# Differential attention's output product: one float product against three products of rounded operands

## What was changed

- `vt` becomes a rounded tensor, and `at` has one beside it in the same memory, `at_hi`; ScalarE writes the high parts into them with the same two copies as before (lines 1175 and 1185). `at_lo` and `vt_lo` are new.
- VectorE makes the low parts from PSUM: `turned_low(i)` subtracts `at_hi` from bank 7, four times a head with 128, 256, 384 and 512 columns, and `values_low()` subtracts `vt` from banks 2 and 3, 1024 columns, once a head. `turned_low(i - 1)` stands between `maxi(2i)` and `combine(i)`, `values_low()` behind `maxi(5)`, and `turned_low(3)` behind `combine(3)`.
- The bank 7 and banks 2 and 3 are given back by VectorE now, not by ScalarE: `turn` and the output product wait for `turned_low`, and `values_low` adds to `drained[1]`.
- The output product is 24 matmuls of rounded operands a head, not 8 of floats.
- One piece of the gate wave moves from between `turn(2)` and `turn(3)` to ahead of `scores(5)`: `fill(4)` and `fill(5)` change places.

```diff
@@ buffers
-        vt = sb("vt", [P, QB, 256], F32, t2)
+        vt = sb("vt", [P, QB, 256], F32R, t2)
         pr = sb("pr", [P, 2, S], F32, t2)
+        over_at = ExitStack()
+        at_hi = sb("at_hi", [P, QB, S], F32R, over_at)
+        over_at.close()
         at = sb("at", [P, QB, S], F32, t2)
+        at_lo = sb("at_lo", [P, QB, S], F32R, t2)
+        vt_lo = sb("vt_lo", [P, QB, 256], F32R, t2)
@@ TensorE
                     def turn(i):
                         pe.wait_ge(s("weights1"), 4 * it + i + 1)
                         if i:
-                            pe.wait_ge(s("turned_out1"), 4 * it + i)
+                            pe.wait_ge(s("turned_low"), 4 * it + i)
...
                     scores(4)
-                    fill(4)
+                    fill(5)
                     scores(5)
                     turn(1)
                     scores(6)
                     fill(3)
                     scores(7)
                     turn(2)
-                    fill(5)
+                    fill(4)
                     turn(3)
                     fill(2)
-                    pe.wait_ge(s("turned_out1"), 4 * it + 4)
+                    pe.wait_ge(s("turned_low"), 4 * it + 4)
                     for f in range(2):
                         for j in range(QB):
-                            mm = pe.matmul(psum[:, 6 + f, j * P:S], vt[:, j, f * P:(f + 1) * P], at[:, j, j * P:S],
-                                           start=j == 0, stop=j == QB - 1)
+                            dst, values = psum[:, 6 + f, j * P:S], slice(f * P, (f + 1) * P)
+                            pe.matmul(dst, vt[:, j, values], at_hi[:, j, j * P:S], start=j == 0, stop=False)
+                            pe.matmul(dst, vt[:, j, values], at_lo[:, j, j * P:S], start=False, stop=False)
+                            mm = pe.matmul(dst, vt_lo[:, j, values], at_hi[:, j, j * P:S], start=False, stop=j == QB - 1)
@@ ScalarE
-                        act.activation(at[:, 0:i + 1, i * P:(i + 1) * P],
+                        act.activation(at_hi[:, 0:i + 1, i * P:(i + 1) * P],
...
                             act.activation(vt[:, :, :], bank(2, 2).rearrange("p a (b n) -> p (a b) n", b=2), ACT.Copy)\
-                               .then_inc(drained[1], 2)
+                               .then_inc(s("turned_out1"), 1)
@@ VectorE
+                    def turned_low(i):
+                        dve.wait_ge(s("turned_out1"), 5 * it + i + 1 + min(i, 1))
+                        dve.tensor_tensor(at_lo[:, 0:i + 1, i * P:(i + 1) * P],
+                                          psum[:, 7, 0:(i + 1) * P].rearrange("p (j n) -> p j n", n=P),
+                                          at_hi[:, 0:i + 1, i * P:(i + 1) * P].bitcast(F32), ALU.subtract).then_inc(s("turned_low"), 1)
+
+                    def values_low():
+                        dve.wait_ge(s("turned_out1"), 5 * it + 2)
+                        dve.tensor_tensor(vt_lo[:, :, :], bank(2, 2).rearrange("p a (b n) -> p (a b) n", b=2),
+                                          vt[:, :, :].bitcast(F32), ALU.subtract).then_inc(drained[1], 2)
...
                     for i in range(QB):
                         if i < QB - 1:
                             maxi(2 * i + 2)
+                        if i:
+                            turned_low(i - 1)
                         combine(i)
                         if i < QB - 1:
                             maxi(2 * i + 3)
+                        if i == 1:
+                            values_low()
+                    turned_low(QB - 1)
```

## The computation

```python
def one_block(args):
    qi, ci = args
    sc = jnp.einsum('bhcqd,bhckd->bhcqk', qi, k).astype(jnp.float32) * scale
    mask = ci[:, None] >= chunk_ids[None, :]
    p = jax.nn.softmax(jnp.where(mask, sc, neg), axis=-1)
    a = p[:, :, 0] - lam * p[:, :, 1]
    return jnp.einsum('bhqk,bhkv->bhqv', a.astype(v.dtype), v)
```

## Baseline

| | |
|---|---|
| median of 3 runs | 3339.67 us (3337.3 to 3341.39) |
| the profiled execution | 3340.5 us, of which the span is 3338.3 us |
| TensorE (PE) busy | 3279.5 us, 98% of the span |
| GpSimd (POOL) busy | 2081.9 us, 62% |
| VectorE (DVE) busy | 1533.2 us, 46% |
| ScalarE (ACT) busy | 956.5 us, 29% |
| TensorE's granted clock, mean | 0.996 of full |

### One profiled run, no edit

How to read it: one execution, slowest core, us unless ns; L and a number is a source line. 1 busy time by engine, 2 the same in 40 slices (tenths; PEclk the granted TensorE clock), 3 DMA queues, 4 the chain that set the end, 5 groups by cost and what they waited for, 6 DMA issues and landing times.

```text
span 3338.3 us, 49306 instructions
## 1 busy us (share of the span) xinstructions
PE 3279.5 (98%) x16876; PEld 2712.3 (81%) x16876; DVE 1533.2 (46%) x2856; ACT 956.5 (29%) x1919; POOL 2081.9 (62%) x2080
## 2 busy tenths in 40 slices
PE   8999999999999999999999999999999999999997
PEld 6888788887888788887888778888888877788886
DVE  6445531106444531107674753443476656434425
ACT  3223211003223211104232541443133335324421
POOL 6656677766656577766557556554866566475555
PEclk9999999999999999999999999999999999999999
DMA  4212122222212222222122212212222222121221
GB/s 143 92 67 75 67 101 101 89 100 89 89 64 75 76 101 88 101 101 102 64 88 87 78 66 99 76 64 76 89 92 78 74 101 76 64 95 70 77 70 69
DMA packets 40834, 281.45 MB, mean 84 GB/s; under 512 B 4864, under 2 KB 5376, under 8 KB 7520
## 3 DMA queue, kind: packets, MB, share of 16 engines
q1 hardware_dynamic: 39680, 277.96, 23.5%
q10 hardware_dynamic: 992, 1.31, 0.1%
HBM read 277.16 MB, written 2.10 MB: 84 GB/s over the span
## 4 chain that ended last, share of the span: by engine, by line
PE 88%; DVE 7%; issue 2%; ACT 2%; POOL 0%; DMA 0%; DVEq 0%; ACTq 0%; SPq 0%; POOLq 0%
PE banks L449 21%; PE banks L451 21%; PE banks L450 21%; PE banks L727 2%; PE banks L725 2%; PE banks L726 2%; PE banks L492 2%; PE banks L493 2%; PE banks L494 2%; PE banks L1024 1%; PE banks L1009 1%; PE banks L697 1%; PE banks L918 1%; PE banks L945 1%; PE banks L998 1%
## 5 line engine op out<-in xcount | busy, mean ns | idle before, releaser
L410 POOL TENSOR_SCALAR whi<-raw 128x512 fp32r<-128x512 f32 x1036 | 717.4, 701 | 1216.4 <-PE banks L451 1021.8
L415 POOL TENSOR_TENSOR wlo<-raw,whi 128x512 fp32r<-128x512 f32 x1036 | 1403.5, 1365 | 0.0
L449 PE MATMUL banks<-xhi,whi 128*128 128x512 f32 x2832 | 1126.7, 398 | 20.1 <-POOLq L402 10.2
L451 PE MATMUL banks<-xhi,wlo 128*128 128x512 f32 x2832 | 1105.0, 390 | 0.0
L450 PE MATMUL banks<-xlo,whi 128*128 128x512 f32 x2832 | 1104.3, 390 | 0.0
L449 PEld LDWEIGHTS banks<-xhi,whi 128*128 128x128 f32 x2832 | 532.8, 188 | 145.1 <-issue 23.6
L451 PEld LDWEIGHTS banks<-xhi,wlo 128*128 128x128 f32 x2832 | 532.3, 188 | 113.7
L450 PEld LDWEIGHTS banks<-xlo,whi 128*128 128x128 f32 x2832 | 533.1, 188 | 108.5 <-issue 1.9
L449 PE MATMUL banks<-yhi,whi 128*128 128x512 f32 x544 | 212.9, 391 | 4.6 <-DVE ylo L1829 2.9
L451 PE MATMUL banks<-yhi,wlo 128*128 128x512 f32 x544 | 211.8, 389 | 0.0
L450 PE MATMUL banks<-ylo,whi 128*128 128x512 f32 x544 | 211.7, 389 | 0.0
(11 more groups left out here) (289 smaller groups left out, 4257.7 us busy)
## 6 DMA issues: line engine op xcount, KB each, us to landing
raw<-weights SPq DMA_DIRECT2D x258, 1024.0 KB, 4.8
x<-x_in SPq DMA_DIRECT2D x4, 512.0 KB, 7.6
raw<-weights SPq DMA_DIRECT2D x4, 512.0 KB, 8.3
out<-merged SPq DMA_DIRECT2D x1, 2048.0 KB, 6.3
rot<-const SPq DMA_DIRECT2D x1, 512.0 KB, 10.3
rot<-const ACTq DMA_DIRECT2D x1, 512.0 KB, 3.7
wide_mask<-const ACTq DMA_DIRECT2D x1, 384.0 KB, 4.5
wide_mask<-const SPq DMA_DIRECT2D x1, 256.0 KB, 10.5
```

What stands on the lines that cost most here:

```text
L410: pool.tensor_scalar(whi[p][:, w], raw[p][:, w], 1.0, 1.0, ALU.mult, ALU.mult).then_inc(s("hi_written"), 1)
L415: return pool.tensor_tensor(wlo[p][:, w], raw[p][:, w], whi[p][:, w].bitcast(F32), ALU.subtract)
L449: pe.matmul(dst, whi[p][:, w], hi[:, k, :], start=start and i == 0, stop=False)
L451: mm = pe.matmul(dst, wlo[p][:, w], hi[:, k, :], start=False, stop=stop and last_k)
```

## Forecast, written ahead of the run

TensorE's queue, busy 98% of the span, bounds the kernel. 0.77 + 0.22 - 0.49 = +0.50 us a head, +4.0 in eight, gives 3344 us; main case 3341 to 3345.5 (chance 0.62), range 3338 to 3349.

## Timing with the edit

The edit hardly moved the run time (+0.3%).

| | before | changed |
|---|---|---|
| median, first comparison (6 runs each) | 3338.49 us | 3348.66 us (3344.9 to 3352.61), ratio 1.003 [1.002, 1.004] |
| median, repeated, both on one chip (33 and 11 runs) | 3340.94 us | 3347.7 us (3343.39 to 3349.82), ratio 1.0019 [1.001, 1.0028] |
| the profiled execution | 3340.5 us, span 3338.3 | 3346.42 us, span 3344.3 |

The account below looks back on a forecast made before the run.

Parts of the forecast that it names:

- The product: Output product as 24 rounded matmuls, narrow ones at 0.116 us: 3.83 us against 4.32, 0.49 us less a head.
- under 0.1 apart: Sign in the output product: narrow matmuls starting closer than this would show their price of 0.116 us wrong.
- The moved piece: `fill(5)` ahead of `scores(5)`: 0.685 us more there, the 0.37 wait at `turn(1)` goes, all that follows comes 0.31 later.
- Steps 3 and 4: `turn(2)` 0.77 us later by VectorE's chain; then `turn(2)` to `turn(3)` 3.98 us as before, TensorE losing 0.9 at `turn(3)`.
- VectorE late at `turn(2)`: Two new subtractions between `maxi(5)` and `combine(2)`: a chain of 4.12 us, `turn(2)` 0.77 us later, 0.46 of it standing still.
- `turn(2)` to `turn(3)`: In each head: 3.98 us as before, with `turned_low(2)` and `maxi(7)` hidden by ScalarE's two exponentials.
- `turn(3)` to the product: Copy, hand-overs and `turned_low(3)` ahead of the output product: 2.10 us against 1.88, 0.22 us more a head.
- Rival B: `values_low` slowed while GpSimd splits a wave: 0.57 more at `turn(2)`, +1.07 a head, 3348 to 3349 us; chance 0.15.
- Rival A: VectorE not late at `turn(2)` (+0.04 a head), or narrow matmuls cost their columns; both -0.31; 3337 to 3340 us; chance 0.17.
- Rival C: Rounded type not taken at the faster rate in the output product: 8.7 us more, near 3412 us; chance 0.02.
- the sum: Whole kernel: 0.77 + 0.22 - 0.49 = +0.50 us a head, +4.0 in eight, giving 3344 us, +0.12%.
- Free: ScalarE's copies, `drained[1]` raised some 5 us later and GpSimd's splits were taken to cost nothing.

Follow-up runs that it names:

- the product alone: Kernel before with only the output product changed to 24 rounded matmuls, all of high parts, no subtractions; 3337.89 against 3341.23 us, ratio 0.9992 [0.9983, 1.0001].

## Looking back

### Why the prediction was nearly right, and where it fell short

1. **The product: confirmed when alone, 0.10 short in the change.** -0.49 was predicted, and alone it gives -0.51. Its first matmul behind a wait starts the next only 0.33 later (174.88 to 175.21), so in the changed kernel it takes 3.93, not 3.83, and gives -0.39. The narrow matmuls start 0.06, 0.11 and 0.11 apart (178.47 to 178.75), and 0.097 in the mean with the product alone. By the prediction's own sign ("under 0.1 apart") its price of 0.116 is wrong. The total came right because the wide matmul behind them lasts 0.28 and not 0.228 (176.84 to 177.12). The trace before had both (between the first and the last of the earlier trace rows):

```profile
2073.03 0.28 PE L999 MATMUL banks<-fox_even 128*128 128x128 f32 x1
2073.15 0.39 PE L998 MATMUL banks<-fox_even 128*128 128x384 f32 x1
2073.38 0.34 PE L999 MATMUL banks<-fox_even 128*128 128x384 f32 x1
```

The narrow ones take 0.06 and 0.12 there, and the first wide one behind them 0.23, the second 0.17; the prediction took 0.174 for both.
2. **The moved piece: the wait at `turn(1)` went, as said.** But the text stopped at "the 0.37 at `turn(1)` goes". The piece put back is worth 0.68 a head: the move gave 0.37 at `turn(1)`, and starting `maxi(5)` a piece later made `turn(1)` to `turn(2)` 0.36 longer (4.42 against 4.06 with the piece back). At `turn(3)`, which has a piece less ahead of it, nothing came back, as ScalarE's chain sets 4.04 there in both (4.00 in the first head alone with the piece back). Steps 3 and 4 had these numbers one by one, but none of them set the move against its absence; the prediction could have said that the change's loss *is* the move.
3. **VectorE late at `turn(2)`: confirmed.** `values_low` 1.22 (1.23 said), `turned_low(1)` 0.42 (0.42), the chain from `maxi(5)`'s start to `turn(2)` 4.06 (4.12 + 0.06 said; the two reads of the maxima, 0.05 each in the sum, take no time of their own). `turn(2)` is late by 0.65 where 0.77 was forecast: `scores(5)` starts a piece of 0.685 later, and from there it is 5.06 (163.71 to 168.77) against 5.09. The overlap of some 0.09 between instructions was needed to get this.
4. **`turn(2)` to `turn(3)`: 4.04 for 3.98.** 0.05 of the 0.06 lies between `turn(2)` and ScalarE's copy (0.58 for 0.53); the chain behind it is the same. That `turned_low(2)` is hidden there holds only while nothing else stands behind `maxi(7)`: with `values_low` there it was 4.21.
5. **`turn(3)` to the product: confirmed**, 2.07 for 2.10. ScalarE's copy starts at 173.50, 0.69 after `turn(3)`, as before.

The head's +0.51 for +0.50 is closer than its terms are. `turn(2)` was late by 0.65 for 0.77, `turn(2)` to `turn(3)` took 0.06 for 0, `turn(3)` to the product 0.19 for 0.22, and the product gave 0.39 for 0.49. The errors, -0.12, +0.06, -0.03 and +0.10, cancel. That is luck.

Rival B (the values' subtraction slowed by GpSimd) is refuted under its own condition. It started at 165.25, while GpSimd ran two splits from 163.70 to 166.38, and took 1.22:

```profile
163.70 2.68 POOL L420 TENSOR_TENSOR wlo<-raw,whi 128x512 fp32r<-128x512 f32 x2
```

With `values_low` behind `maxi(7)` it ran at 168.58, while GpSimd stood idle from 165.54 to 178.89, and took 1.22 as well. The Trainium skill ("GPSIMD Engine Reference", Specifications) has contention with VectorE only for instructions with two inputs in SBUF or in a two-port mode. The trace agrees: this one reads PSUM on one side, and takes 1.22 us beside GpSimd and without it. Rival A's first half (VectorE not late) is refuted by the idle time ahead of `turn(2)` (0.24 by the profile; 0.40 by the distance from `scores(6)`). Its second half holds in part: 0.097 for 0.116, a third of the way to 0.057, but nothing of it reached the total. Rival C is refuted by the product alone.

**The step that failed is the sum**, with the paragraph "Free" ahead of it: it took eight heads for the whole, and let everything outside stand at zero. The heads gave 4.1 us. The spans differ by 6.0, and the medians by 6.8 (repeat) and 10.2 (first comparison). Both medians, 3347.7 and 3348.66, lie above what the prediction allowed its main case (3345.5 and 2 us of spread), the repeat by 0.2 only; they are inside its range only through the room left for rival B, which is refuted. That too is luck. The control with ten instructions shows a loss of such a size that has nothing to do with what the change computes: +5.8 by the medians, and 3.0 by the matched matmuls, where the change has 3.8 and 5.3 outside its heads. Nothing stood for this in the sum. Some of the first comparison's excess is clock: three of its six runs of the changed kernel were granted 0.995, where the repeat had two of eleven.

What stays open. Why the place of VectorE's code should matter, and whether it is the place: the runs show that ten instructions bring the 0.36 us at two places and larger lags of TensorE around them, and that twenty don't, not by what means. How much of the lags at 1925 to 2050 and 2780 to 2900 us is chance. Why the first comparison gave 3.4 us more than the repeat, beyond the clock. And whether the half-clock stretches are more frequent in the changed kernel, or only fall so.

### What to carry to other kernels

On the engine that bounds, a filler moved ahead of a producer step starts the consumer's chain later by its whole length, here 0.685 us. Moving it there pays only if that chain has slack, so follow the chain from the moved step to the *last* wait, and not only to the one that the move removes. Low parts cost nothing where their engine waits for another one anyway (`turned_low(2)`), and up to their full length where it doesn't: look for the gap before choosing the place. And before a difference of 0.2% is explained by a mechanism, run a control of the same kernel with the same number of instructions that do nothing; here it moved the median by 5.8 us, and the change by 6.8.

### What was not expected of the hardware

- Ten small VectorE instructions in each layer, run once, made the kernel before 5.8 us slower (ratio 1.0021 [1.0012, 1.003]), and twenty did not (0.9998 [0.9989, 1.0007]). An idle time of 0.23 became 0.59 far behind them, without another engine in it.
- Stretches of 3.4 us at half of TensorE's clock turn up near the same five places of this kernel, in some executions and not in others; two profiles of one program differed by 5.7 us in span, and one of them had three, the other none.
- A rounded matmul of 512 columns behind a wait or behind a group of narrow ones lets the next start after 0.28 to 0.33, not 0.23 (174.88 to 175.21 in the change, 175.35 to 175.63 with the product alone).
